# Delta-rule recurrence of a transformer chain: head pairs on the two column halves of TensorE, both head groups in step, chunk outputs behind the state steps

### What does this kernel compute?

```python
def rwkv7_scan(r, decay, k, v, kk, a):
    def step(state, inp):
        r_t, w_t, k_t, v_t, kk_t, a_t = inp
        sa = jnp.einsum('bhvk,bhk->bhv', state, -kk_t)
        state = (state * w_t[:, :, None, :]
                 + sa[..., None] * (kk_t * a_t)[:, :, None, :]
                 + v_t[..., None] * k_t[:, :, None, :])
        return state, jnp.einsum('bhvk,bhk->bhv', state, r_t)
    ...
    _, y = lax.scan(step, state0, xs)
```

### Which lines change?

It rewrites the block loop of `rwkv_stage` on all engines.

- **Both head groups in step.** The products of both groups come first, then both values, then power step j of group 0 and of group 1 in turn. `Pt0`, `P0` and `Nt` hold 8 heads, not 4, so they got other places. Instead of `settled`, TensorE waits until just the banks of its own group are freed (`powers_in`, `sums_in`).
- **DI and spreads.** VectorE makes DI of pair j after power step j, spreads v of pairs 0 and 1 after steps 0 and 1, and the rest after the last step. The spread of beta is GpSimd's, in a new `pool_part`, which starts after the four transposed copies.
- **Pairs.** Head 2m goes to PSUM partitions 0 to 63 and head 2m + 1 to 64 to 127 of one bank. `GT` is a block-diagonal 128x128 matrix for each pair and chunk, whose zero quarters are set once by two GpSimd memsets in the stage before. DI comes in by one matmul with the full identity. A state step is 4 matmuls of 128x128 by 64 columns and an add of 128x256. ScalarE copies each pair in two halves into GT and once into H.
- **Outputs.** `R` is one bank for all heads and adds `r_e` on VectorE in place of an identity matmul. The sums lie in bank 7 throughout: v and Z terms before the steps, and after the matmuls of each state step the 8 matmuls of 16 columns of that chunk. Two new signals hand bank 7 over. The last block leaves out the last state, which nothing reads.

```diff
+                steps_ = view(HT, HC * NCH, P)
+                G(pool.memset(steps_[0:64, :, 64:P], 0.0))
+                G(pool.memset(steps_[64:P, :, 0:64], 0.0))
+                tell(G, pool_to_pe)
...
+            GT, H = view(HT, HC, NCH, P), work.take(HC, NCH, 64)
+            S = work.take(NCH + 1, HC, 64)
+            spread = work.take(2, 3, 2, NCH * 64)
...
+                    def power_step(o, j):
+                        pe.wait_ge(dve_banks.freed.sem, powers_in[o])
+                        Pj, Ptj = P0[j % 2], Pt0[j % 2]
+                        for left, right in ((Pj, Ptj), (Ptj, Pj))[:(2, 2, 1, 0)[j]]:
                             bank = dve_banks.claim(pe)
-                            for q, h in enumerate(heads):
-                                ins = mm(bank[:, P * q:P * q + P], Ptj[:, q, :], Z[:, h, :], True, True)
+                            for q, h in enumerate(QUADS[o]):
+                                ins = mm(bank[:, P * q:P * q + P], left[:, h, :], right[:, h, :], True, True)
                             full(dve_banks, ins)
-                        dve_banks.settled(pe)
-                        for q, h in enumerate(heads):
-                            dve_to_pe.wait(pe)
-                            base = 64 * o
-                            flat = lambda a: a.rearrange("p c e -> p (c e)")
-                            sp3 = spread[:, q % 2]
-                            bank = act_banks.claim(pe)
-                            mm(bank[0:64, :], eye(h), flat(DI[:, h // 2])[base:base + 64, :], True, False)
-                            full(act_banks, mm(bank[0:64, :], Z[:, h, 0:64], flat(sp3[:, 0]), False, True))
-                            bank = act_banks.claim(pe)
-                            mm(bank[0:64, :], ke_tok[:, 64 * h:64 * h + 64], flat(sp3[:, 1]), True, False)
-                            full(act_banks, mm(bank[0:64, :], beta_tok[:, 64 * h:64 * h + 64], flat(sp3[:, 2]), False, True))
+                        powers_in[o] = dve_banks.filling
+
+                        pe.wait_ge(dve_banks.freed.sem, sums_in[o])
...
+                    for j in range(4):
+                        for o in range(2):
+                            power_step(o, j)
+                    for m in range(HC):
+                        dve_to_pe.wait(pe)
+                        pool_to_pe.wait(pe)
+                        sp3 = spread[:, m % 2]
+                        bank = act_banks.claim(pe)
+                        mm(bank[:, :], ident, DI[:, m].rearrange("p c e -> p (c e)"), True, False)
+                        for p in range(2):
+                            ins = mm(bank[64 * p:64 * p + 64, :], Z[:, 2 * m + p, 0:64], sp3[:, 0, p, :], False, True)
+                        full(act_banks, ins)
+                        bank = act_banks.claim(pe)
+                        for k, left in ((1, ke_tok), (2, beta_tok)):
+                            for p in range(2):
+                                ins = mm(bank[64 * p:64 * p + 64, :], left[:, P * m + 64 * p:P * m + 64 * p + 64],
+                                         sp3[:, k, p, :], k == 1, k == 2)
+                        full(act_banks, ins)
...
                     for c in range(NCH):
                         dve_banks.settled(pe)
-                        bank = dve_banks.claim(pe)
-                        for h in range(8):
-                            ins = mm(bank[0:64, 64 * h:64 * h + 64], GT[0:64, h, c, :], S[0:64, c, h, :], True, True)
-                        full(dve_banks, ins)
...
+                        if c < NCH - 1 or B < NX - 1:
+                            bank = dve_banks.claim(pe)
+                            for m in range(HC):
+                                ins = mm(bank[:, 64 * m:64 * m + 64], GT[:, m, c, :], S[:, c, m, :], True, True)
+                            full(dve_banks, ins)
+                        for m, p in PAIRS:
+                            ins = mm(sums[64 * p:64 * p + 64, P * m + CH * c:P * m + CH * c + CH],
+                                     S[64 * p:64 * p + 64, c, m, :], R[64 * p:64 * p + 64, m, CH * c:CH * c + CH],
+                                     False, c == NCH - 1)
+                    ins.then_inc(recurrent_out_full.sem, 1)
+                    dve_banks.settled(pe)
...
+            def pool_part():
+                for B in range(NX):
+                    dve_to_pool.wait(pool)
+                    for m in range(HC):
+                        n = HC * B + m
+                        if n >= 2:
+                            pool.wait_ge(act_banks.full.sem, act_at[0] + 2 * n - 2)
+                        for p in range(2):
+                            src = beta_tok[:, P * m + 64 * p:P * m + 64 * p + 64]
+                            G(pool.tensor_tensor(spread[:, m % 2, 0, p, :].rearrange("p (c e) -> p c e", e=64),
+                                                 mid(src, NCH), last(const("chunk_of"), 64), ALU.mult))
+                        tell(G, pool_to_pe)
```

More of the change, by code:

```diff
@@ L1972, in rwkv_stage @@
             act_at = [0]
+            QUADS = (range(0, 8, 2), range(1, 8, 2))
+            PAIRS = [(m, p) for m in range(HC) for p in range(2)]
             def pe_part():
@@ L1998, in pe_part, with products @@
                         full(dve_banks, ins)
-                    for o in range(2):
-                        heads = range(o, 8, 2)
+                    powers_in, sums_in = {}, {}
+                    def products(o):
                         for left, right in ((beta, kappa), (kappa, beta), (key, kappa), (beta, r_e), (key, r_e)):
                             bank = dve_banks.claim(pe)
-                            for q, h in enumerate(heads):
+                            for q, h in enumerate(QUADS[o]):
@@ L2011, in pe_part @@
                         full(dve_banks, ins)
[L2012 to L2030 removed]
+                        sums_in[o] = dve_banks.filling
@@ new lines, in power_step @@
+                        pe.wait_ge(dve_banks.freed.sem, sums_in[o])
+                        bank = dve_banks.claim(pe)
+                        for q, h in enumerate(QUADS[o]):
+                            ins = mm(bank[:, P * q:P * q + P], Ptj[:, h, :], Z[:, h, :], True, True)
+                        full(dve_banks, ins)
+                        sums_in[o] = dve_banks.filling
+                    for o in range(2):
+                        products(o)
+                    for o in range(2):
+                        with_values(o)
@@ new lines, in pe_part @@
+                    bank = dve_banks.claim(pe)
+                    for m, p in PAIRS:
+                        ins = mm(bank[64 * p:64 * p + 64, P * m:P * m + P], Z[:, 2 * m + p, 0:64], Y1[:, 2 * m + p, :], True, True)
+                    full(dve_banks, ins)
+                    if B:
+                        recurrent_out_taken.wait(pe)
+                    sums = psum[7]
+                    for left, right in ((v_tok, Y2), (Z[:, :, 64:P], Y1)):
+                        for m, p in PAIRS:
+                            mm(sums[64 * p:64 * p + 64, P * m:P * m + P], left[:, 2 * m + p, :], right[:, 2 * m + p, :],
+                               m == 0 and right is Y2, False)
@@ L2128, in dve_part @@
                 tell(V, dve_to_pe)
-                spreads, products0 = 0, act_at[0]
+                products0 = act_at[0]
                 for B in range(NX):
@@ L2157, in dve_part @@
-                        for q, h in enumerate(heads):
-                            if spreads >= 2:
-                                dve.wait_ge(act_banks.full.sem, products0 + 2 * spreads - 2)
-                            spreads += 1
-                            for k, src in enumerate((beta_tok[:, 64 * h:64 * h + 64], v_tok[:, h, :], Z[:, h, 64:P])):
-                                ins = dve.tensor_tensor(spread[:, q % 2, k], mid(src, NCH), last(const("chunk_of"), 64), ALU.mult)
-                                if k == 2:
-                                    V(ins)
-                            tell(V, dve_to_pe)
@@ L2167, in dve_part @@
[L2167 to L2179 removed]
+                        masked(o)
@@ new lines, in dve_part @@
+                    for o in range(2):
+                        values_in(o)
+                    for j in range(4):
+                        for o in range(2):
+                            power_in(o, j)
+                        steps_of(j)
+                        if j < 2:
+                            spread_out(j, 1)
+                    for m in range(HC):
+                        if m >= 2:
+                            dve.wait_ge(act_banks.full.sem, products0 + 2 * (HC * B + m - 1))
+                            spread_out(m, 1)
+                        spread_out(m, 2)
+                        tell(V, dve_to_pe)
@@ new lines, in dve_part @@
+                    if B:
+                        V(dve.tensor_copy(S[:, 0], S[:, NCH]))
+                    tell(V, dve_to_pe)
+                    bk = dve_banks.take(dve)
```

(8 more changed lines are left out.)

137 lines of the change are left out of this document (49 added, 88 removed).

### Where does the old version spend its time?

The page is one execution under the profiler, slowest core; times in us unless marked ns, Lnnn a source line. Parts: engine busy times, 40 slices in busy tenths (PEclk is TensorE's granted clock), DMA queues, the critical chain, the costliest instruction groups (busy, mean ns, idle before and its releaser), DMA issues.

```text
span 3045.5 us, 29805 instructions
## 1 busy us (share of the span) xinstructions
PE 2489.2 (82%) x11662; PEld 1331.0 (44%) x11662; DVE 900.3 (30%) x1732; ACT 314.7 (10%) x708; POOL 153.6 (5%) x140
## 2 busy tenths in 40 slices
PE   6979968777874788878777588668888999989999
PEld 3535542222221455323323166345654854446844
DVE  2784351010011564100101025552422200472201
ACT  2122120000001111000000011110001000111000
POOL 0550000000000000000000002000000000000000
PEclk8978979999997857899999888676768999989999
DMA  8284739999996132899999650100003433414432
GB/s 309 94 291 168 250 132 374 428 428 428 428 429 272 36 147 97 329 428 428 428 428 429 258 186 22 62 1 1 1 1 110 163 138 138 142 56 154 147 139 96
DMA packets 142613, 654.33 MB, mean 215 GB/s; under 512 B 8369, under 2 KB 24881, under 8 KB 117809
## 3 DMA queue, kind: packets, MB, share of 16 engines
q1 hardware_dynamic: 130704, 609.96, 50.4%
q0 software_dynamic: 6336, 23.07, 2.0%
q10 hardware_dynamic: 5472, 19.93, 1.6%
HBM read 619.38 MB, written 33.55 MB: 214 GB/s over the span
## 4 chain that ended last, share of the span: by engine, by line
PE 60%; DMA 24%; DVE 10%; issue 3%; ACT 1%; POOL 1%; SPq 1%; DVEq 0%; ACTq 0%; POOLq 0%
PE bank L300 57%; DMA big<-in_ex_down 22%; DVE big L303 1%; POOL big L773 1%; PE bank L673 1%; DMA big<-in_ex_gate 1%; DMA big<-in_mod_w 1%; SPq L1347 0%; DVE big L507 0%; DMA big<-results,bigi 0%; DVE big L773 0%; DVE big L720 0%; DMA big<-h_rows,bigi 0%; PE bank L812 0%; DVE big L804 0%
## 5 line engine op out<-in xcount | busy, mean ns | idle before, releaser
L300 PE MATMUL bank<-big 128*32 128x512 f32 (+13 forms) x10662 | 2332.7, 532 | 420.2 <-issue 157.8
L300 PEld LDWEIGHTS bank<-big 128*32 128x32 f32 (+6 forms) x10662 | 1203.2, 167 | 1475.7 <-issue 1260.2
L1613 DVE COPY big<-bank 128x512 f32<-128x512 f32 x32 | 22.1, 692 | 604.5 <-PE bank L1465 604.5
L303 DVE SCALAR_TENSOR_TENSOR big<-big 128x512 f32<-128x512 f32 (+5 forms) x141 | 129.1, 915 | 78.4 <-ACTq L285 72.0
L1605 DVE TENSOR_TENSOR big<-big,bank 128x512 f32<-128x512 f32 x32 | 34.7, 1083 | 281.8 <-PE bank L300 281.8
L1667 ACT ACTIVATE big<-bank 128x512 f32<-128x512 f32 x64 | 34.7, 594 | 598.5 <-PE bank L300 598.5
L625 DVE TENSOR_TENSOR big<-big,bank 128x512 f32<-128x512 f32 x16 | 11.0, 687 | 275.4 <-PE bank L300 275.4
L497 PE MATMUL bank<-big 128*128 128x128 f32 x176 | 33.1, 355 | 65.3 <-DVEq L285 64.4
L2349 DVE TENSOR_SCALAR big<-bank 128x256 f32<-128x256 f32 x64 | 27.2, 425 | 164.5 <-PE bank L300 164.5
L1660 ACT ACTIVATE big<-bank 128x512 f32<-128x512 f32 x32 | 19.1, 597 | 415.5 <-PE bank L300 415.5
L497 PEld LDWEIGHTS bank<-big 128*128 128x128 f32 x176 | 28.0, 186 | 69.0 <-DVEq L285 67.4
(11 more groups left out here) (258 smaller groups left out, 1078.5 us busy)
## 6 DMA issues: line engine op xcount, KB each, us to landing
big<-in_ex_gate SPq DMA_DIRECT2D x64, 2048.0 KB, 17.0
big<-in_ex_up SPq DMA_DIRECT2D x64, 2048.0 KB, 19.3
big<-in_ex_down SPq DMA_DIRECT2D x64, 2048.0 KB, 19.4
big<-in_mod_w SPq DMA_DIRECT2D x24, 2048.0 KB, 9.9
big<-in_w_up SPq DMA_DIRECT2D x16, 2048.0 KB, 8.9
big<-in_w_down SPq DMA_DIRECT2D x16, 2048.0 KB, 7.8
results<-big ACTq DMA_DIRECT2D x32, 512.0 KB, 10.1
big<-in_w_in_ar SPq DMA_DIRECT2D x7, 2048.0 KB, 8.0
```

The costliest lines, as they stand in the source:

```text
L300: return pe.matmul(out, lhsT, rhs, start=start, stop=stop, skip_group_check=True)
L303: return dve.scalar_tensor_tensor(out=out, in0=in0, scalar=scalar, in1=in1, op0=op0, op1=op1)
L1613: dve.tensor_copy(hidT[:, s].rearrange("p c t -> p (c t)"), psum[4][:, :]).then_inc(hT_sb, 1)
```

### How fast was the old version?

| what | value |
| --- | --- |
| median of 3 runs | 3043.16 us (3038.46 to 3054.36) |
| the profiled execution, its own time | 3047.37 us |
| its span, first to last instruction | 3045.5 us |
| mean granted TensorE clock | 0.873 |
| TensorE, matmuls | 2489.2 us busy, 82% |
| VectorE | 900.3 us, 30% |
| ScalarE | 314.7 us, 10% |
| GpSimd | 153.6 us, 5% |
| recurrence, block 0 | 2002.20 to 2142.90 us |
| recurrence, block 1 | 2142.90 to 2283.75 us |

### What was expected?

TensorE was taken to bound the kernel, with the delta-rule recurrence deciding. Savings of 12.0 + 14.4 + 27.3 = 53.7 us a block, 107 in both, gave 3047.4 less 107, 2940 us; range 2915 to 2978.

### What happened to the run time?

The kernel now needs 4.1% less time.

| | before | changed |
| --- | --- | --- |
| median, beside each other on one chip | 3040.81 us | 2915.49 us (2915.0 to 2940.19) |
| ratio to before | | 0.9594 (95%: 0.9548 to 0.964) |
| span of the profiled execution | 3045.5 us | 2913.2 us |
| mean granted TensorE clock | 0.873 | 0.888 |
| recurrence, first transpose to the end of the last copy of outputs | 281.4 us | 153.6 us |

What follows compares the result with a forecast made beforehand.

Steps and rivals of the forecast that it cites:

- strict turns of VectorE and GpSimd: Spreads of pairs 2 and 3: the engines work one after the other, 1.2 us more a pair, 2.4 in all.
- Part 1, both groups in step: Transposes, products and powers of both head groups: 48.3 us become 36.3, 12.0 saved a block.
- Part 2, pairs: Step matrices and sources, head pairs on column halves: 36.5 us become 22.1, 14.4 saved a block.
- The cold start: First pair after the 2.9 us gap: TensorE starts cold, 3.3 us more.
- Part 3, sums: 24 matmuls of 128x128 on halves ahead of the state steps: 3 us a block.
- Steps: State steps with outputs behind them: 3.2 us each at half clock, 25.6 us in block 0, 23.6 in block 1.
- Small edits: Two GpSimd memsets of the zero quarters, beside the other recurrence: 0 us taken, bounds 0 and 8.
- the joins: ScalarE's tail and the recurrence's last copy: 1 us less saved a block.
- Halves one after the other: Rival, 12%: pairing works for wide streams only; block 102.8 us, 38 saved, 2971 us.
- Full clock through the steps: Rival, 12%: TensorE no longer idles 0.84 us a step, so the clock stays full; step 2.1 us, total 2922.
- Groups in step giving less: Rival, 10%: VectorE's insertions and the four banks hold TensorE back, 5 to 6 us a block stay; 2951 us.
- A change of half that drains the array: Rival, 3%, slower side: 112 changes of half or form a block; slower kernel from 0.41 us each.

Runs made afterwards that it cites:

- the run with gap fillers: Changed kernel plus unread 512-column matmuls: 12 ahead of the first transposes, 3 after each block's last power; 2921.71 us, ratio 0.9588.
- the control: Changed kernel with both heads of a pair written to partitions 0 to 63 in products and sums, so no halves; 2940.25 us, ratio 0.9668.

### Why was the prediction right, and where its sizes were off?

Its kind and its stage held, and so did the three mechanisms that carry the sum: groups in step, pairs on halves, outputs behind the steps. Its strict turns of VectorE and GpSimd did not, and several sizes were off. The forecast for the two blocks was 174.0 us (2 x 87.0), the windows sum to 153.85: 20.15 us more gained than booked. That the time lies in the range all the same is luck: the range went down to 2915 for a clock that stays full through the steps, and it did not stay full. By its own steps:

- **Part 1, both groups in step: 36.3 forecast, 36.55 and 37.10 measured**, with TensorE busy 31.2 and 31.7 (forecast 31.4). The serial end is 3.42 us without a weight load (forecast 2.9). The insertions are in the rows: VectorE's two spreads at 2024.06, then TensorE 1.82 us idle at 2026.99. Over both blocks the part is 1.05 us longer than forecast. A spread is 0.72 us, not 0.63: the rows of three in 1.90 run without a wait between them, and here VectorE waits for each.
- **Part 2, pairs: 22.1 forecast, 18.00 and 18.05 measured; three terms mis-sized.** The pairs themselves: 16.4 against 15.2 (3.78 as in the run with gap fillers, 3.85, 3.84 and 3.69 without their waits). I had let only the inner records overlap, 9 places a pair; both halves start together and it is 8 places and a change of form. The cold start: 3.3 against 1.65. I took it from a head that ran at half clock to its end; here the loads come every 0.43 us again after 2037.3. The granted clock was 0.50 for 6.75 us there (2029.80 to 2036.55) and for 3.35 us here (2033.75 to 2037.10). Why the full clock is back sooner is open. GpSimd: 1.2 us a pair against 0.70 and 0.50, and with GpSimd idle these waits are 0.70 and 0.62. The row of 5.71 us made me book strict turns. In the 5.83 us in which GpSimd is at work in the pairs, it does its four products (4.3 us at the 1.08 of its own, 2.16 for two while VectorE works from PSUM) and VectorE about 4.1 (2.9 us at 0.72): 7.3 us of work in 5.8. The Trainium skill, SBUF — State Buffer, Who interferes with whom, has the port held for a whole instruction by one engine: that both engines slow down here agrees with it (VectorE from 0.72 to 1.08 in the mean of eight, GpSimd from 1.08 to 1.5), but by strict turns it would have been 10.1 us for the 8.66 measured. The measurement decides: less than turns.
- **Part 3, sums: 3 forecast, 2.75 measured.** Steps: 25.6 and 23.6 against 20.00 and 18.65. The two steps before the clock is down (1.70 and 1.96) are 2.7 us of the 5.6; I had put all eight at half clock though the earlier trace rows showed that the steps begin at full. The half-clock step is 2.87, not 3.2 (my lower bound was 2.9): 1.7 us. What stands before the first add and behind the last, 2.0 us where an eighth step was booked, is the rest.
- **Small edits: 0 forecast.** The memsets last 1.80 us each beside the other recurrence, and TensorE asks for them about 100 us later, as forecast. For the joins I had taken 1 us a block; none shows.
- **Rivals.** Halves one after the other would have a pair at 6.0: the control has 6.35 for it and the changed kernel 3.69, so it fell. Full clock through the steps did not come by itself, and its reason was wrong, since the idle time went and the clock fell to half all the same. Its price of 2.1 a step was too high: a step at full clock takes 1.70, and 2.04 with a filler in it. Groups in step giving less: no. A change of half that drains the array: two loads a few ns apart on two halves and 3.69 us a pair exclude it. A change of form costs about 0.09 us at full clock (in the pair at 2047.14 the second DI record starts at 2047.68 and the first of the halves at 2048.20, 0.52 us against 0.43), less than the 0.15 to 0.19 that was booked for each from rows at half clock. The Trainium skill, TensorEngine Tiling (Array Packing), Tiling Modes, has a change of mode drain the engine and a change of tile not; that only the change of form costs something here agrees with it.

### What carries over to other kernels?

Two 64-wide matmuls on the two column halves cost what one does if they stand next to each other in the program, also at 16 columns; keep them within about four records. Small matmuls that an add must follow can hold others of their own stage for almost nothing (0.32 us for 8, at half clock), and a stage of small matmuls may run faster with a wide one added, if its granted clock is at half. When a waiting chain is shortened, look which engine's debt the next wait stands on: two products of 0.72 us cost 1.7 us of wait and a cold start where they were moved to.

### What did the runs show of the hardware that I had not expected?

- TensorE starts records on the other half ahead of their turn: in the order half by half, a matmul on the second half (2046.25) starts before one on the first half that stands earlier in the program (2047.10). Twelve records take eight places in that order and six in pairs. In pairs the two first records start 7 ns apart.
- The granted clock fell from 1.0 to 0.5 in stretches with TensorE busy 19.96 of 20.00 us, and stayed at 1.00 in the same stretch with one matmul of 256 columns added to each step: 2.04 us in place of 2.87.
- The clock of a stretch is not set by its own instructions alone: block 1's way to its first pair, with the powers interleaved, ran at 1.00, 0.94 and 0.68 in three kernels, 35.0, 37.1 and 47.9 us. With the groups apart it was 0.73 and 52.6 us. Why block 1 and not block 0 stays open.
- A GpSimd product of 128x512 takes 1.08 us (two in 2.16) while VectorE reads PSUM and 1.4 to 1.5 while VectorE makes products from SBUF.
